# Scans and attention of a layer in one block, with the last scan norm between attention steps, and two changes of order in the routed block

**Profile.** One profiled execution on the slowest core, in us unless ns is written; L12 is line 12 of the kernel. 1 busy time (PEld: TensorE's weight loads), 2 busy tenths in 40 slices (PEclk: granted clock), 3 DMA queues, 4 the chain that ended last, 5 costly groups with the idle time before them and its releaser, 6 DMA issues. The chain is left out here.

```text
span 3164.3 us, 34699 instructions
## 1 busy us (share of the span) xinstructions
PE 2856.0 (90%) x14126; PEld 1565.2 (49%) x14126; DVE 1270.8 (40%) x1819; ACT 860.5 (27%) x1334; POOL 257.1 (8%) x379
## 2 busy tenths in 40 slices
PE   7899999798997899999698995999797999999868
PEld 4576865355553476765355553444354344433333
DVE  1153617467532162617467532697124011010133
ACT  1411214255421411214355421236002101010022
POOL 0000000001110000000000111350003000000020
PEclk9999999899998999999899997999897999999979
DMA  3011110101013011110101013113326999999761
GB/s 126 23 27 34 34 34 14 67 1 67 27 60 108 22 28 27 41 27 21 67 1 67 27 54 108 40 58 142 118 77 243 420 378 393 399 396 404 314 261 67
DMA packets 140639, 381.50 MB, mean 121 GB/s; under 512 B 10304, under 2 KB 81856, under 8 KB 115648
## 3 DMA queue, kind: packets, MB, share of 16 engines
q1 hardware_dynamic: 126656, 328.92, 28.0%
q0 software_dynamic: 6912, 25.17, 2.1%
q10 hardware_dynamic: 6912, 25.17, 1.9%
HBM read 328.90 MB, written 50.33 MB: 120 GB/s over the span
## 5 line engine op out<-in xcount | busy, mean ns | idle before, releaser
L2081 PE MATMUL ex_p<-arena,ex_xT 128*32 128x512 f32 (+2 forms) x1696 | 339.2, 601 | 18.3 <-DMA arena<-in_w 11.9
L452 PE MATMUL u_gs_b<-u_hT,u_gs_w 128*128 128x512 f32 x512 | 228.1, 602 | 3.9 <-ACT u_gs_f L593 3.9
L452 PE MATMUL v_gs_b<-v_hT,v_gs_w 128*128 128x512 f32 x512 | 227.0, 600 | 3.0 <-ACT v_gs_f L593 3.0
L2081 PEld LDWEIGHTS ex_p<-arena,ex_xT 128*32 128x32 f32 (+2 forms) x1696 | 120.8, 133 | 219.7 <-issue 213.0
L1362 PE MATMUL mx_p<-hT,arena 128*128 128x512 f32 x512 | 222.3, 597 | 6.3 <-DMA arena<-in_w_in 6.3
L2158 DVE TENSOR_TENSOR ex_h<-ex_p,ex_s 128x512 f32<-128x512 f32 x24 | 26.8, 1118 | 368.6 <-ACT ex_s L2136 368.6
L2104 PE MATMUL ex_py<-arena,ex_hT 128*32 128x512 f32 (+2 forms) x848 | 169.4, 594 | 0.8 <-ACT ex_hT L2142 0.8
L1362 PEld LDWEIGHTS mx_p<-hT,arena 128*128 128x128 f32 x512 | 98.0, 192 | 129.9 <-issue 123.2
L452 PEld LDWEIGHTS u_gs_b<-u_hT,u_gs_w 128*128 128x128 f32 x512 | 96.9, 192 | 121.4 <-issue 114.6
L452 PEld LDWEIGHTS v_gs_b<-v_hT,v_gs_w 128*128 128x128 f32 x512 | 96.5, 191 | 120.5 <-issue 113.7
L448 PE MATMUL u_gs_b<-u_gs_w,u_hT 128*128 128x128 f32 x1024 | 117.5, 276 | 0.0
(11 more groups left out here) (477 smaller groups left out, 4290.8 us busy)
## 6 DMA issues: line engine op xcount, KB each, us to landing
arena<-in_w SPq DMA_DIRECT2D x192, 1024.0 KB, 19.7
u_gs_w<-in_w_in SPq DMA_DIRECT2D x24, 512.0 KB, 4.0
v_gs_w<-in_w_in SPq DMA_DIRECT2D x24, 512.0 KB, 4.0
slot_results<-ex_y ACTq DMA_DIRECT2D x24, 512.0 KB, 8.0
arena<-x_layers SPq DMA_DIRECT2D x16, 512.0 KB, 4.2
arena<-in_w_in SPq DMA_DIRECT2D x16, 512.0 KB, 4.0
slot_results<-zero_row SPq DMA_DIRECT2D x1, 8192.0 KB, 25.3
u_lf_x<-in_x SPq DMA_DIRECT2D x8, 512.0 KB, 6.1
```

Of the source, the lines that this page charges most:

```text
L452: last = nc.tensor.matmul(out[0:w, :], wt[:, n % SCAN_RING, k, 0:w], half(hT[:, k], f), start=(k == 0), stop=(k == KT - 1))
L2081: last = nc.tensor.matmul(ps[c:c + width, :], xT[:, b % 2, k, c:c + width], w13(n, j, k), start=(k == 0), stop=(k == KT - 1))
```

**Timings so far.**

| | us |
|---|---|
| median of 3 runs (lowest, highest) | 3163.84 (3162.89, 3165.53) |
| profiled execution: its time | 3166.05 |
| profiled execution: its span, first to last instruction | 3164.3 |
| busy: TensorE, DVE, ACT, POOL | 2856.0, 1270.8, 860.5, 257.1 |

**Computes.**

```python
h = rms_norm(x, norm_pre[layer]);  proj = h @ w_in[layer]
y_a = gla_branch(...)    # 4 heads, scans in both directions, y = rms_norm(o) * silu(g)
y_b = diff_branch(...)   # 4 heads, below
y_c = hgrn_branch(...)   # 4 heads, scans in both directions, y = rms_norm(o) * silu(g)
x = x + rms_norm(concatenate([y_a, y_b, y_c]) @ w_out[layer], norm_post[layer])

def block(qblk):         # diff_branch, for 128 queries of a head: two softmaxes
    p = softmax(einsum('cbhqd,cbhkd->cbhqk', rope(qblk), rope(k)))
    return einsum('bhqk,bhkv->bhqv', p[0] - lam * p[1], v)
```

```python
x = x + concatenate([y_conv, y_lru]) @ w_out
hf = rmsnorm(x, g_ffn); eid, gate = hier_route(hf)        # 2 of 32 experts for a token
x = x + sum over the token's experts of gate * (silu(hf @ w1[e]) * (hf @ w3[e])) @ w2[e]
e = rmsnorm(p @ w_ple, g_ple_proj)                        # used at the end
```

**Patch.** The scans and the attention of a layer share one block. `gated_scans` no longer opens a block: it returns a `Scans` object with its engines' programs, which `layer_attend` calls at the start of its own; the attention has no large tiles of its own and uses those of the scans whose contents are dead. PSUM too: the two scores lie in the scans' pair of projection banks (`gs_b`) and in the tile of the last states, projections in the tile of the last output, transposes and products in the two halves of the tile of the last norm. The norm of the last output is taken apart: `norm_sum` (TensorE) and `norm_root` (ACT) come in step 1 of the attention (`NORM_AT`), `norm_scale` (DVE) in two halves in steps 2 and 3. `PROJECT_AT` moves one place forward: steps 0, 1, 3, 5, 7, 9, 11, 13. New waits stand where a tile's last reader must be done.

In `project_route` the transpose of p moves behind the product and the transposes of the tile before, and ACT's square ahead of the copy of that transpose. In `RANK_ORDER` rank 7 moves from the ninth place to the first. The rest of the diff is indentation, left out here.

```diff
-        pb = [ctx.enter_context(nc.psum_tensor(tag + f"gs_b{i}", [P, HALF], F32)) for i in range(2)]
+    pair = ctx.enter_context(nc.psum_tensor(tag + "gs_b", [P, 2, HALF], F32))
+    pb = [pair[:, i] for i in range(2)]
...
-                pool.wait_ge(s_yo, 16 * len(fin))
...
+    def norm_sum(pe, u, vt):
+        o_sq.wait(pe, (u, vt))
+        slot_free(pe, "n", u, vt)
+        out = slot("n", u, vt)
+        for f in range(2):
+            last = nc.tensor.matmul(out[:, f, :], K[:, K_H:K_H + P], half(sq[:], f), start=True, stop=True)
+        last.then_inc(n_sum.sem, 1)
...
-                    for vt in range(un["nv"]):
+            for vt in range(un["nv"] if u < NU - 1 else 0):
                 for b in after_out[u][vt]:
                     project(b)
...
+                norm_sum(pe, u, vt)
...
+                if m < len(fin) - 1:
+                    norm_root(act, u, vt)
...
+    def norm_scale(dve, f):
+
+        if f == 0:
+            n_root.wait(dve, fin[-1])
+            o_used.wait(dve, fin[-1])
+        nc.vector.reciprocal(half(rt[:], f), half(rt[:], f)).then_inc(s_rr, 1)
+        dve.wait_ge(s_rr, f + 1)
+        last = nc.vector.tensor_tensor(half(yo, f), half(yo, f), half(rt[:], f), ALU.mult)
+        if f == 1:
+            last.then_inc(y_done.sem, 1)
...
+    tail = dict(
+
+        scores=(pair[:].rearrange("p a n -> p (a n)"), slot("u", NU - 1, 1)[:].rearrange("p a n -> p (a n)")),
+        projected=slot("o", NU - 1, 0), turned=slot("n", NU - 1, 0),
+
+        wqk=wt, qk23=At, e=x, w=fd, wT=flat(vs[:], 0), y01=flat(vs[:], 1), raw=raw, across=across, short=q, post=St,
+        yg=(gate[:, 0], gate[:, 1], km[0][:], km[1][:]))
+
+    def scores_free(pe):
+        bank_read.all(pe)
+        U_used.all(pe)
+        pe.wait_ge(s_rc, len(turns))
+
+    def projection_free(pe):
+        o_used.all(pe)
+
+    def turned_free(pe):
+        n_root.all(pe)
...
+    def gates_free(sp):
+        y_done.all(sp)
+        n_sum.all(sp)
+        sp.wait_ge(s_yo, 16 * len(fin))
...
-        PROJECT_AT = {min(2 * n + 1, 14): n for n in range(len(turns))}
-        TURN_AT = {min(2 * n + 2, 15): n for n in range(len(turns))}
+    PROJECT_AT = {max(2 * n - 1, 0): n for n in range(len(turns))}
+    TURN_AT = {g + 1: n for g, n in PROJECT_AT.items()}
+    NORM_AT = 1
...
         def _(sp):
+            scans.sync(sp)
             for j in range(2):
-                    sp.dma_start(wqk[:, j], wqk_dram(j)).then_inc(s_wqk, 16)
-                sp.dma_start(post[:], post_dram).then_inc(s_post, 16)
+                for name in (("A2", "A3"), ("A1", "g3"))[j]:
+                    scans.weights_free(sp, name)
+                sp.dma_start(wqk[j], wqk_dram(j)).then_inc(s_wqk[j], 16)
+            scans.states_free(sp)
+            sp.dma_start(post, post_dram).then_inc(s_post, 16)
+            scans.gates_free(sp)
...
         def _(pe):
+            scans.tensor(pe)
...
                 if n == 0:
-                        pe.wait_ge(s_wqk, 32)
+                    scans.projection_free(pe)
+                if f == 0:
+                    pe.wait_ge(s_wqk[wh], 16)
...
+                if a == 0 and part == 0:
+                    scans.turned_free(pe)
...
+                if g == 0 and c == 0:
+                    scans.scores_free(pe)
...
+                if g == NORM_AT:
+                    scans.norm_sum(pe)
                 if g in PROJECT_AT:
                     project(PROJECT_AT[g])
...
+                if g == NORM_AT:
+                    scans.norm_root(act)
                 if g in PROJECT_AT:
...
                 if g in TURN_AT:
                     turned(TURN_AT[g])
+                if NORM_AT < g <= NORM_AT + 2:
+                    scans.norm_scale(dve, g - NORM_AT - 1)
...
-RANK_ORDER = (31, 16, 11, 18, 14, 0, 26, 29, 7, 9, 2, 23, 21, 4, 10, 3, 28, 24, 6, 8, 13, 12, 15, 5, 22, 30, 27, 17, 1, 19, 25, 20)
+RANK_ORDER = (7, 31, 16, 11, 18, 14, 0, 26, 29, 9, 2, 23, 21, 4, 10, 3, 28, 24, 6, 8, 13, 12, 15, 5, 22, 30, 27, 17, 1, 19, 25, 20)
...
-            act.wait_ge(s_et, t + 1)
-            nc.scalar.activation(pT[:, t].rearrange("p k c -> p (k c)"), pl[1][:, 0:PLE], ACT.Copy).then_inc(s_ec, 1)
             act.wait_ge(s_x3, t + 1)
             if t:
                 act.wait_ge(s_sq, t)
             nc.scalar.activation(sq[:], xt[:, t % NX, :], ACT.Square, accum_out=ss[:, t:t + 1]).then_inc(s_sq, 1)
+            act.wait_ge(s_et, t + 1)
+            nc.scalar.activation(pT[:, t].rearrange("p k c -> p (k c)"), pl[1][:, 0:PLE], ACT.Copy).then_inc(s_ec, 1)
...
         for t in range(TT):
-            embed_turn(pe, t)
             product(pe, t)
             if t:
                 turn(pe, t - 1)
+            embed_turn(pe, t)
```

More of the change, by code:

```diff
@@ new lines, in gated_scans @@
+    sb = lambda name, shape, dt=F32: ctx.enter_context(nc.sbuf_tensor(tag + name, shape, dt))
+    wa = sb("gs_wa", [P, 2 * P])
+    q = sb("gs_q", [P, SEQ])
+    fd = sb("gs_f", [P, 2, SEQ])
+    x = sb("gs_X", [P, 4, SEQ])
+    T = sb("gs_T", [P, 2, HALF])
+    G = sb("gs_G", [P, NU, 2, TT])
+    km = [sb(f"gs_km{i}", [P, SEQ]) for i in range(2)]
+    At = sb("gs_A", [P, 4, SEQ])
+    vs = sb("gs_v", [P, TT, 512])
+    St = sb("gs_S", [P, 2, TT, GLA_DV])
+    gate = sb("gs_g", [P, 2, SEQ])
+    raw = sb("gs_raw", [P, 2, HALF])
@@ new lines, in gated_scans @@
+    s_chain, s_yo, s_rr = S("gs_chain"), S("gs_yo"), S("gs_rr")
+    gla_log = [(d, f) for d in range(2) for f in range(2)]
+    proj_done, bank_read = Signal(S("gs_proj"), banks), Signal(S("gs_read"), banks)
+    groups = [[(f, hp) for f in range(2) for hp in range(un["heads"] // 2)] for un in units]
+    NG = [len(g) for g in groups]
+    keys_ready = Signal(S("gs_kr"), range(1, NU))
+    diag = [(u, g) for u in range(NU) for g in range(NG[u])]
+    scored_keys = [(u, v, g) for u in range(NU) for v in range(LEVELS + 1) for g in range(NG[u])]
@@ new lines, in gated_scans, with half, slot_free @@
+    use_no = {k: i for i, k in enumerate(uses)}
+    slot = lambda *k: pg[use_no[k] % 3]
+    def half(ap, f):
+        return ap[:, f * HALF:(f + 1) * HALF]
+    def slot_free(pe, *k):
+        n = use_no[k]
+        if n < 3:
+            return
+        kind, u, *at = uses[n - 3]
+        if kind == "s" and at[0] == 0:
+            diag_copied.wait(pe, (u, at[1]))
+        elif kind == "s":
+            copied.wait(pe, (u, *at))
+        elif kind == "k":
+            k_tok.wait(pe, (u, at[0]))
+        elif kind == "u":
+            U_used.wait(pe, (u, at[0]))
+        elif kind == "o":
+            o_used.wait(pe, (u, at[0]))
+        else:
+            n_root.wait(pe, (u, at[0]))
@@ new lines, in gated_scans, with crossed, sync @@
+    KF, QB, QF, KB = range(4)
+    def crossed(x, rows, first, second, at, n, B):
+        a0, count = rows
+        return bass.AP(x, a0 * 4 * SEQ + first * SEQ + at, [[4 * SEQ, count], [2 * B, n // (2 * B)],
+                                                           [(second - first) * SEQ + B, 2], [1, B]])
+    def sync(sp):
+        sp.dma_start(wa[:], wa2(l)).then_inc(s_wa, 16)
+        for i, (name, off, w) in enumerate(SCAN_LOADS):
+            if i >= SCAN_RING:
+                proj_done.wait(sp, (SCAN_LOADS[i - SCAN_RING][0], 1))
+                sp.dma_start(wt[:, i % SCAN_RING, :, 0:w], w_in(l, off, w)).then_inc(s_w[i % SCAN_RING], 16)
@@ new lines, in projection_free, with raw_free, weights_free, states_free @@
+    def projection_free(pe):
+        o_used.all(pe)
+    def turned_free(pe):
+        n_root.all(pe)
+    def raw_free(act):
+        act.wait_ge(s_rc, len(turns))
+    def weights_free(sp, name):
+        proj_done.wait(sp, (name, 1))
+    def states_free(sp):
+        o_sum.all(sp)
+    def gates_free(sp):
+        y_done.all(sp)
+        n_sum.all(sp)
+        sp.wait_ge(s_yo, 16 * len(fin))
+    last = fin[-1]
+    return Scans(sync, gpsimd, tensor, scalar, vector, tail, lambda pe: norm_sum(pe, *last), lambda act: norm_root(act, *last),
+                 norm_scale, scores_free, projection_free, turned_free, raw_free, weights_free, states_free, gates_free)
@@ new lines, in layer_attend @@
+    ss = sb("op_ss", [P, TT, 2])
+    rstd = sb("op_r", [P, TT])
+    wo = hT
+    ps_s, ps_r = tail["scores"], [tail["projected"][:, f] for f in range(2)]
+    ps_t, ps_o = tail["turned"][:, 0].rearrange("p (k n) -> p k n", n=P), tail["turned"][:, 1]
+    s_s, s_m, s_e, s_w2, s_t2, s_wT, s_pv, s_y, s_yt, s_ye, s_c = (
+        S("da_s"), S("da_m"), S("da_e"), S("da_w2"), S("da_t2"), S("da_wT"), S("da_pv"), S("da_y"),
+        S("da_yt"), S("da_ye"), S("da_chain"))
+    s_wqk, s_pj, s_rw, s_rc = [S("da_wqk0"), S("da_wqk1")], S("da_pj"), S("da_rw"), S("da_rc")
```

1392 lines of the change are left out of this document (666 added, 726 removed).

**Effect.** The edit saved 1.8% of the run time.

The changed kernel takes 3104.53 us (median; 3103.09 to 3109.39), the kernel before 3163.36 measured beside it: a ratio of 0.9817, 95% interval 0.9801 to 0.9832, or 58.8 us less. 3103 was forecast. Its profiled execution took 3105.40 (span 3103.6), 60.65 less than the profiled execution of before.

What follows compares the result with a forecast made beforehand. TensorE, busy for 90% of the span, was taken as the bound, so only its idle and slow stretches could give time: 41.6 + 14.4 + 4.3 = 60.3 us off the 3163.84 median, given as 3103, range 3094 to 3119.

Steps and rivals of the forecast that it cites:

- (a): Scans and attention in one block, per layer: 13.8 + 7.0 = 20.8 us saved, 41.6 for two layers.
- step 3: Fourth step of a layer's attention, partly at the low clock level: length kept at 13.30 us.
- step 1: Second step of a layer's attention: starts at 588.0 behind projection 0, 14.5 us ahead of before.
- the second load of the exponential's table: On ACT after the norm's root, in line with the exponentials: costs 1.28 us a layer; 2.66 with the skill's drain.
- steps 14 and 15: Late attention steps, without the last projection and the wait for rotated keys: 13.1 us instead of 20.09, 7.0 saved a layer.
- the projection in step 0: First step of attention: waits for the scans' last DVE instruction until 581.0, takes 7.03 us, ends at 588.0.
- DVE's cover: The norm's two halves, 7.8 us a layer, hidden in attention's early steps, with about 3 and 2 us to spare.
- Rival 1: DVE becomes the bound early in attention: the norm's 7.8 us exposed in both layers, 15.6, giving 3119; chance 0.15.
- (b): Start of the route stage: first product no longer waits for the tile of p, 14.4 us saved, bounds 12.5 to 16.3.
- (c): Experts' order with rank 7 first: 4.3 us of early waits for weights saved, bounds 0 and 5.
- rival 2: The experts' ring gives the 4.3 us back, rank 7's places coming free late: 3108; chance 0.12.
- The slower case: Attention steps grow because engines meet on shared PSUM tiles; at 1.0 us a step, 3167; chance 0.03.

Runs made afterwards that it cites:

- the old places: The changed kernel with the eight attention projections put back in steps 1, 3, 5, 7, 9, 11, 13, 14: 3116.87 us, ratio 0.9857 to the kernel before.
- the experiment: The changed kernel with the reciprocal of the norm's second half done three times on DVE: 3114.37 us, ratio 0.9852 to the kernel before.

**Why the prediction was right, point by point.**

**What bounds the kernel.** Right: idle stretches of TensorE at three places, and each undone by itself came back (25.1 and 12.3 for two parts of the first, 14.9 for the second; the third's 4.8 lies within the intervals, and the traces give it about 3).

**(a), 41.6 forecast, 40.1 measured.** The walk holds at each step to 0.2 us until step 3: the projection waits for the last DVE instruction of the scans, step 1 follows it, the root is hidden behind projection 1, and the second load of the exponential's table, 1.28, is on the path of step 2. Its price by the Trainium skill ("ScalarE: Activation LUTs", section "What ACT_TABLE_LOAD costs", which adds a drain of some 1.38) would have put step 3 later; the trace of after shows 0.02 us between a load and its use, and none of that drain.

What is missing, 0.9 of the 1.5, is step 3, kept at 13.30: it lasted 13.76 (13.70 in the second layer). All of its scores were at the low level (3.7, for 3.02 in the earlier trace rows). The longer wait ahead of it (3.44 for 2.02) doesn't explain that: behind the same 3.44 us step 3 lasted 13.31 to 13.97 in the five other kernels that have this wait, and behind 2.02 us 13.30 to 14.62. With rank 7 in its old place, first layer, it took 13.32:

```profile
602.97 1.01 PE L1038 MATMUL u_gs_b<-u_da_qk 64*128 64x512 f32 x1 [3.44 <-ACT u_gs_X L1087]
...
616.29 0.69 PE L1038 MATMUL u_gs_b<-u_da_qk 64*128 64x512 f32 x1
```

So 13.30 lies at the low end of what these kernels show, and what sets the length of the low level is open. The term that was mis-sized is steps 14 and 15, which lasted 13.35 and not 13.1: step 14 took 6.72 as I had it, step 15 took 6.63 for 6.40, with 0.80 of wait for ACT at its end where step 16 of before had 0.57. 6.7 were saved and not 7.0.

Why it is 20 and not less is what the old places showed. The prediction saw the shift's gain in steps 14 and 15 alone and let the projection in step 0 cost 3.0 against DVE's and ACT's time. It took step 1 at the high level without saying why it would be; it is that projection which keeps it there, and without it step 1 lasted 2.7 longer (13.43 for 10.71).

**DVE's cover.** Right, and tight as said: in step 3 it had 2.9 us to spare by the experiment, where I had 2. In step 2 it was larger than the 3 that I had: step 3's second maxima are ready at 614.2, and the exponential that needs them starts at 619.63 behind the weights' copy. Rival 1 did not come.

**(b), 14.4 forecast, 14.6 measured.** The first product was partly at the low level, as kept (15.67, granted clock 0.89; the next took 14.00).

**(c), 4.3 forecast, about 3 measured.** The term was too large by about 1. The prediction took 4.3 from one execution and counted all of it as gained. The early waits are gone in the profile after, as said, but the old order brought back 3.4 of them and not 4.3, and in five of the eight kernels with rank 7 first 0.6 to 1.3 are left ahead of the fourth pass, which is the sign that the prediction gave for rival 2. That the late waits "stay" holds in the mean (6.2 in passes of two), not in the profile after (7.2). By the mean of 8.3 against 11.0 and 11.9 the gain is 2.7 to 3.6. Why these waits differ from one execution to the next is not shown.

**The slower case.** It did not come: an ordinary step on the shared PSUM tiles lasts 6.37, as on tiles of its own.

**The sum.** 60.3 forecast. 40.1 + 14.6 + 3.3 = 58.0 by the trace after; the profiled executions differ by 60.65, and the 2.7 that are left lie in stretches with the same instructions (the second layer's front took 2.2 less, 67.5 for 69.7 us, its scans 1.7 more; the route stage behind its second product 1.0 more; the experts 2.3 less beside their waits for weights, which are the shorter waits for the gathered rows and their copies; the last stage 0.9 less; all others less than 0.5 each). That the forecast of the whole was closer than its parts is luck of 2 us, less than the times tell.
